# A hybrid attention/convolution layer on eight cores: folded squares, a reordered head stage, fewer identity turns, a last store in three parts

### What does this kernel compute?

```python
proj = x @ w_in[layer]
q, k, v, qi, ki, wi, gate_b, gate_c, h = _split_cols(proj, IN_SPLIT_SIZES)
...
attn_out = _dsa_attention(q, k, v, qi, ki, wi)
conv_out = _short_conv(h, gate_b, gate_c, conv_w[layer])
mixed = jnp.concatenate([_rms_norm(attn_out, g[:ATT_WIDTH]),
                         _rms_norm(conv_out, g[ATT_WIDTH:])], axis=-1)
x = _layer_norm(DEEPNORM_ALPHA * x + mixed @ w_out[layer], ln1_g[layer], ln1_b[layer])
gate, up = jnp.split(x @ w_gate_up[layer], 2, axis=-1)
ffn = (jax.nn.silu(gate) * up) @ w_down[layer]
x = _layer_norm(DEEPNORM_ALPHA * x + ffn, ln2_g[layer], ln2_b[layer])
```

### Which lines change?

Both sums of squares: the four tiles are added to one tile ahead (on GpSimd for the convolution, on VectorE for the attention), and a single matmul with ones sums that. The turn of head 0's probabilities and the logits of head 2 are issued between the third and the fourth tile of `conv_input("h")`, and ScalarE copies head 0's turned probabilities ahead of the last convolution tiles. `keep_clock` at norm 1 runs 24 turns in place of 36, and the 8 behind the turns of z1 are dropped. GpSimd starts its last low part (the fifth feed-forward chunk) when all five pieces of x1_lo are made, not when z1 is. The last store goes out as columns 0 to 512, 512 to 768 and 768 to 1024 in place of two halves.

```diff
+STORES = [slice(0, 512), slice(512, 768), slice(768, 1024)]
...
-WARM_START, WARM_NORM, WARM_X1 = 44, 36, 8
+WARM_START, WARM_NORM = 44, 24
...
-            for half in range(2):
-                sp.wait_ge(finished, half + 1)
-                sp.dma_start(out[:, half * 512:half * 512 + 512], y2[:, half * 512:half * 512 + 512]).then_inc(stored, 16)
-            sp.wait_ge(stored, 32)
+            for n, cut in enumerate(STORES):
+                sp.wait_ge(finished, n + 1)
+                sp.dma_start(out[:, cut], y2[:, cut]).then_inc(stored, 16)
+            sp.wait_ge(stored, 16 * len(STORES))
...
-            def conv_input(kind):
+            def conv_input(kind, tiles=range(CT)):
...
-                for c in range(CT):
+                for c in tiles:
...
             def attention_squares():
-                pe.wait_ge(o_squared, 1)
-                for c in range(CT):
-                    mm = pe.matmul(ps[:, 2, 0:2], o_square[:, c, :], ones, start=(c == 0), stop=(c == CT - 1))
-                mm.then_inc(o_summed, 1)
+                pe.wait_ge(o_folded, 1)
+                pe.matmul(ps[:, 2, 0:2], o_square[:, 0, :], ones, start=True, stop=True).then_inc(o_summed, 1)
 
             def conv_squares():
-                pe.wait_ge(squared, 1)
+                pe.wait_ge(conv_folded, 1)
                 pe.wait_ge(const_made, 1)
                 pe.wait_ge(conv_out, 3)
-                for c in range(CT):
-                    mm = pe.matmul(ps[:, 1, 0:2], tapped[:, c, :], ones, start=(c == 0), stop=(c == CT - 1))
-                mm.then_inc(conv_mean, 1)
+                pe.matmul(ps[:, 1, 0:2], tapped[:, 0, :], ones, start=True, stop=True).then_inc(conv_mean, 1)
...
             conv_input("c")
-            conv_input("h")
+            conv_input("h", range(CT - 1))
+            turn_probs(0)
+            logits(2)
+            conv_input("h", [CT - 1])
             for h in range(HEADS):
-                turn_probs(h)
-                if h + 2 < HEADS:
+                if h:
+                    turn_probs(h)
+                if 0 < h < HEADS - 2:
                     logits(h + 2)
...
                             for g in range(len(X1_GROUPS)):
                                 turn_z1(g)
-                            keep_clock(WARM_X1, 6)
...
             highs(AT["wo", 6] + 1)
+            copy_probs(0)
             conv_copy(2)
-            copy_probs(0)
             highs(AT["wo", 7] + 1)
...
             lows(AT["wo", 6] + 1)
+            pool.wait_ge(squared, 1)
+            link(pool.tensor_tensor(tapped[:, 0:2, :], tapped[:, 0:2, :], tapped[:, 2:4, :], ALU.add))
+            pool.tensor_tensor(tapped[:, 0, :], tapped[:, 0, :], tapped[:, 1, :], ALU.add).then_inc(conv_folded, 1)
             pool.wait_ge(conv_lo, CT)
...
             root(rstd[:, 0:1], var_eps[:, 0:1]).then_inc(root_ready, 1)
-            pool.wait_ge(z1_ready, len(X1_GROUPS))
+            pool.wait_ge(x1_low, len(X1_GROUPS))
             lows(FIRST_GU + POOL_GU)
...
+            dve.wait_ge(o_squared, 1)
+            link(dve.tensor_tensor(o_square[:, 0:2, :], o_square[:, 0:2, :], o_square[:, 2:4, :], ALU.add))
+            dve.tensor_tensor(o_square[:, 0, :], o_square[:, 0, :], o_square[:, 1, :], ALU.add).then_inc(o_folded, 1)
             lows(FIRST_GU + 2)
...
-            for cut, step in zip(halves, steps):
+            for cut, step in zip(STORES, (steps[0], steps[1], steps[1])):
                 scaled(cut, step)
```

More of the change, by code:

```diff
@@ L368, in build @@
         gate_out, conv_done = sem("gate_out"), sem("conv_done")
-        squared, conv_mean, conv_rooted = sem("squared"), sem("conv_mean"), sem("conv_rooted")
+        squared, conv_folded, conv_mean, conv_rooted = sem("squared"), sem("conv_folded"), sem("conv_mean"), sem("conv_rooted")
         conv_hi, conv_lo = sem("conv_hi"), sem("conv_lo")
@@ L376, in build @@
         rinv_ready, rinv_spread, rinv_copied = sem("rinv_ready"), sem("rinv_spread"), sem("rinv_copied")
-        o_squared, o_summed, o_mean, o_rooted = sem("o_squared"), sem("o_summed"), sem("o_mean"), sem("o_rooted")
+        o_squared, o_folded, o_summed, o_mean, o_rooted = sem("o_squared"), sem("o_folded"), sem("o_summed"), sem("o_mean"), sem("o_rooted")
         mixed, mine_scaled = sem("mixed"), sem("mine_scaled")
```

### Where does the old version spend its time?

How to read it: one execution, slowest core, us unless ns; L and a number is a source line. 1 busy time by engine, 2 the same in 40 slices (tenths; PEclk the granted TensorE clock), 3 DMA queues, 4 the chain that set the end, 5 groups by cost and what they waited for, 6 DMA issues and landing times.

```text
span 303.0 us, 4454 instructions; the slowest of 8 cores (300.5 to 303.0 us)
## 1 busy us (share of the span) xinstructions
PE 287.9 (95%) x1652; PEld 242.0 (80%) x1652; DVE 246.2 (81%) x367; ACT 174.9 (58%) x253; POOL 98.4 (32%) x87
## 2 busy tenths in 40 slices
PE   8689999999999999999998999999999999999990
PEld 8477997757887888888996888978888888888880
DVE  1567984799999999999947768768999888988946
ACT  3566835764555251723079879088778877777710
POOL 1051029994079964410119784330000000000001
PEclk9999999999999999999999999999999999999996
DMA  6999927004940224950077249999999999999401
GB/s 155 305 326 262 264 80 210 1 3 165 296 163 2 61 77 132 316 180 0 2 277 278 70 147 270 312 327 349 328 315 348 296 330 329 329 344 299 195 0 69
DMA packets 17749, 62.21 MB, mean 205 GB/s; under 512 B 2240, under 2 KB 2496, under 8 KB 17728
## 3 DMA queue, kind: packets, MB, share of 16 engines
q1 hardware_dynamic: 17728, 61.93, 63.5%
HBM read 61.40 MB, written 0.52 MB: 204 GB/s over the span
## 4 chain that ended last, share of the span: by engine, by line
PE 80%; DVE 6%; DMA 5%; POOL 3%; issue 3%; ACT 2%; SPq 1%; DVEq 0%; POOLq 0%; ACTq 0%
PE banks L627 25%; PE banks L578 11%; PE banks L580 11%; PE banks L579 11%; PE banks L681 5%; DMA raw_b<-xs 3%; PE banks L776 3%; PE banks L763 2%; PE banks L624 2%; DMA raw<-wstream 2%; DVE scores L1275 1%; PE banks L652 1%; PE banks L697 1%; PE banks L638 1%; PE banks L701 1%
## 5 line engine op out<-in xcount | busy, mean ns | idle before, releaser
L627 PE MATMUL banks<-w_hi,x_hi 128*128 128x512 f32 x144 | 57.3, 399 | 3.1 <-DVE x_lo L453 1.7
L627 PE MATMUL banks<-w_hi,x_lo 128*128 128x512 f32 x144 | 57.4, 399 | 0.0
L627 PE MATMUL banks<-w_lo,x_hi 128*128 128x512 f32 x144 | 56.6, 393 | 0.0
L446 ACT ACTIVATE w_hi<-raw 128x1024 fp32r<-128x1024 f32 (+2 forms) x55 | 54.4, 1027 | 2.6 <-PE banks L627 2.1
L455 DVE TENSOR_TENSOR w_lo<-raw,w_hi 128x1024 fp32r<-128x1024 f32 (+2 forms) x42 | 51.5, 1263 | 2.8 <-ACT w_hi L446 2.5
L1288 DVE TENSOR_SCALAR_CACHE_REDUCE mask<-scores,small 128x1024 bf16<-128x1024 f32 x31 | 39.6, 1279 | 1.0
L455 POOL TENSOR_TENSOR w_lo<-raw,w_hi 128x1024 fp32r<-128x1024 f32 x13 | 31.0, 2407 | 19.1 <-ACT w_hi L446 15.3
L1152 POOL TENSOR_TENSOR small<-small 128x1 f32<-128x1 f32 x4 | 3.6, 911 | 102.7 <-DVE small L1385 101.5
L578 PE MATMUL banks<-w_hi,x_hi 128*128 128x512 f32 x88 | 35.6, 405 | 0.7 <-DVE x_lo L1409 0.7
L627 PEld LDWEIGHTS banks<-w_hi,x_hi 128*128 128x128 f32 x144 | 27.1, 188 | 10.3 <-DVE x_lo L453 2.0
L580 PE MATMUL banks<-w_hi,x_lo 128*128 128x512 f32 x88 | 34.6, 393 | 0.0
(11 more groups left out here) (175 smaller groups left out, 579.2 us busy)
## 6 DMA issues: line engine op xcount, KB each, us to landing
raw<-wstream SPq DMA_DIRECT2D x61, 512.0 KB, 10.6
raw_b<-wstream SPq DMA_DIRECT2D x21, 512.0 KB, 13.2
raw_s<-wstream SPq DMA_DIRECT2D x16, 512.0 KB, 12.2
raw_b<-xs SPq DMA_DIRECT2D x5, 512.0 KB, 8.8
raw<-wqi SPq DMA_DIRECT2D x4, 520.0 KB, 9.0
raw_s<-xs SPq DMA_DIRECT2D x2, 512.0 KB, 11.2
gains<-norms SPq DMA_DIRECT2D x2, 512.0 KB, 17.5
conv_x<-conv_in SPq DMA_DIRECT2D x1, 520.0 KB, 8.4
```

The costliest lines, as they stand in the source:

```text
L446: act.activation(high, whole, ACT.Copy).then_inc(w_high, 1)
L627: mm = pe.matmul(dst, row, part, start=first, stop=last)
```

### How fast was the old version?

| what | value |
|---|---|
| time, median of 3 runs | 303.92 us |
| the profiled execution's own time | 304.85 us |
| its span, slowest core (the others from 300.5 us) | 303.0 us |
| TensorE busy | 287.9 us (95%) |
| VectorE busy | 246.2 us (81%) |
| ScalarE busy | 174.9 us (58%) |
| GpSimd busy | 98.4 us (32%) |
| granted TensorE clock, 140 to 290 us, as a share of full | 1.00 |
| DMA share, 194 to 260 us / 260 to 290 us | 0.99 to 1.00 / 0.79 |
| what TensorE waited for from 196 us to the end | once, 0.7 us, for VectorE's x1_lo |
| last matmul ends / last store's data ready / end | 295.5 / 300.4 / 303.0 us |

### Did it help?

The edit cost 0.6% of the run time.

| | before | changed |
|---|---|---|
| time, median of 20 runs each | 304.81 us | 306.98 us |
| ratio, with its 95% interval | | 1.006 (1.0034 to 1.0087) |
| profiled execution: its own time / slowest core's span | 304.85 / 303.0 us | 305.11 / 303.3 us |

The change makes the kernel slower by 0.6%, about 1.8 us, where 2.6 us less were forecast. A span is the time from the first to the last instruction of one core.

A forecast was written before the change was run, and what follows sets the result against it. TensorE was taken to bound the kernel where the change acts. 0.5 us reaching norm 1, 1.9 us at norm 1 and 0.2 us from the store sum to 2.6 us: 303.9 to 301.3 us, range 299.7 to 303.4 us.

The forecast's parts named there:

- the new order of the head stage: At the turn of head 2, where TensorE waits for ScalarE: the earlier turns give back some 0.3 of 0.8 us idle.
- the folds: At both sums, 0.98 and 0.79 us on TensorE: a quarter of the matmuls shrinks them by about 0.7 and 0.6 us.
- Norm 1: Behind z1: 1.4 us from fewer identity turns, about 1.0 us from x1_lo, less 0.5 us for later pieces: 1.9 us gained.
- the low part moved behind x1_lo: At norm 1: of 1.58 us for two x1_lo pieces beside GpSimd's low part, about 1.0 us goes.
- The smaller last store: At the kernel's end: gives 0.2 us.
- a granted clock that falls with fewer identity turns: Feed-forward start: clock at half level costs about 3.7 us, kernel about 305 us; no chance of its own given.
- the fewer turns: At norm 1: 36 identity turns outlast the first z1 piece, 197.65 against about 196.2 us; 1.4 us come back.

### Why was the prediction wrong?

The times below are read in the traces and counted from the start of VectorE's first masked logits, a point ahead of all that the change moves; z1 are the centred rows of norm 1, o_turned the normalised heads' output that VectorE makes ahead of it.

**Main cause: the new order of the head stage.** The forecast said that the earlier turn of head 0 and logits of head 2 would give back some 0.3 us of TensorE's 0.8 us of idle time at head 2. With the order put back alone, the changed kernel's last matmul came 1.4 us earlier and its mean span fell from 302.5 to 300.9 us, under the 301.5 us of the kernel before; with the order alone on top of the kernel before, the last matmul came 0.8 us later. This step failed twice over. The turn and the logits take 1.8 us of TensorE wherever they stand; ahead of the fourth convolution tile they made its copy by ScalarE start at 7.3 us, not at 5.5 us. The forecast saw that ScalarE stands behind that copy and still counted 0.3 us as won; TensorE waited 1.35 us at head 2 and not 0.80 us. And it left out GpSimd, whose whole convolution starts from that copy, 1.8 us later too. ScalarE takes up the convolution's result between the exponentials of heads 4 and 5, so the turn of head 5 came at 19.6 us and not at 18.8 us. That is the 0.8 us which the order costs by itself. With one of ScalarE's other instructions moved out of the way the wait at head 2 fell to 0.46 us and the turns of heads 2 to 4 came 0.9 us earlier; but ScalarE then stood 1.72 us for GpSimd's convolution, and the turn of head 5 was at 19.6 us again.

Beside the folds (the tiles of squares added to one ahead of the sums) the order costs 0.6 us more. GpSimd's low parts begin 0.9 us later by the order alone and 1.6 us later with the fold ahead of them too, and overlap VectorE's two low parts for longer. These take 3.10 us before, 3.15 us with the order alone, 3.80 us with the folds in the old order and 4.39 us with both. So o_turned, which stands behind them, comes 1.4 us later than with the folds in the old order.

**The folds: right in size, but not there.** Smaller sums were to save 1.3 us of TensorE, of which, with the head stage, 0.5 us were to reach norm 1. With the sums of four tiles put back TensorE came to the identity turns 1.1 us later, so the size was about right. In the old order 0.56 us of it reach z1. In the new order nothing does: with the folds undone z1 moved by 0.05 us, as VectorE, late by the order and by its fold, ends at the same time as TensorE.

**Norm 1: 1.9 us forecast, 0.1 us measured.** The forecast's terms came nearly as written up to the end of the first gate and up block: counted from z1, the first feed-forward matmul came 2.3 us earlier than before, and the turn of the x1 rows near the end of that block 1.7 us earlier. Then the gain went: the turn of the first hidden product came 0.2 us earlier, the last matmul 0.1 us. With the identity turns alone the second row block waits 1.4 us for an x1_lo beside GpSimd's low part, and 0.56 us are left at the last matmul. That loss was foreseen, and its cure, the low part moved behind x1_lo, was counted as 1.0 us won. It moved the collision instead: the low part then ran beside VectorE's three low parts ahead of the first hidden product, which took 5.68 in place of 3.49 us. TensorE waited 0.4 us for GpSimd's chunk and 0.6 us for the product, and the stage behind z1 took 0.4 us more than with the low part in its old place. The failing step is that the low part's new place was priced at nothing, and a gain at the first matmul taken as a gain at the last.

**The smaller last store: 0.2 us forecast, none measured.** One more VectorE instruction took 0.13 us ahead of it, and the way from the last row scaled to the end did not get shorter: over the eight cores it took 2.45 to 2.62 us before and 2.48 to 2.98 us changed. With the order or the folds put back and the store still in three parts it took 2.47 to 2.77 us.

**The rival, a granted clock that falls with fewer identity turns, did not come.** In the changed kernel's trace the granted clock is 1.00 in every stretch up to 290 us on all eight cores, though TensorE idles 1.07 us between the identity turns and the z1 turns.

**The sum.** At the last matmul: the order and the folds together 0.8 us later at z1, the fewer turns 0.56 us earlier, the moved low part 0.4 us later, 0.7 us later in all, as the traces show (144.24 against 143.55 us). Behind it the eight cores take 7.70 us to the end in the mean, before 7.38 us. Ahead of the masked logits nothing was lost in the two traced executions: they start at 150.4 us in the mean of eight cores, before at 150.6 us. The timed loss is about 1.8 us with an interval from 1.0 to 2.7 us (0.34 to 0.87% of 304.8 us), and mean spans differ by 1.0 us, which is about what the traces give behind the masked logits. The time goes by the slowest of eight cores, and what it shows beyond that 1.0 us was not settled.

### What carries over to other kernels?

An instruction moved ahead on the busiest engine pushes back whatever it passes: before the move, follow every reader of the passed work through the in-order queues of the other engines, not just the wait that the move is meant to fill. Where two engines slow each other, moving one of the pair's instructions out of one collision needs a look at what the other does in its new place. And a gain at the start of a stage counts only when the first product that another engine must make there comes earlier too.

### What was not expected of the hardware?

Two engines' elementwise work slowed both: behind norm 1 a GpSimd low part took 3.31 in place of 2.36 us, and VectorE's three low parts beside it 5.68 in place of 3.49 us. In the head stage only one of them paid: GpSimd's three low parts took 7.07 or 7.08 us in each of four kernels, while VectorE's two took 3.10, 3.15, 3.80 and 4.39 us as the two stretches overlapped for 0.88, 0.94, 1.59 and 2.17 us. There each further microsecond of overlap cost VectorE a whole one.

And a milestone counted from an event inside the kernel repeats to 0.1 to 0.2 us over eight cores that come to that event 1.5 to 2.4 us apart (the kernels before and changed, and the one with the order put back), so a trace can resolve a part of a change that the spans of single executions can't.
